# High weight tile times high and low activations in one 512-column matmul for the c gate, pooling input and branch gate jobs

## The edit

The jobs `c`, `u`, `ga`, `gp` and `gt` call `project_both` in place of `project`. It multiplies each high weight tile by the high and the low activations in one matmul of 512 columns. The result lies in two banks: the high x high part (`main_part`) in the first halves, and the rest (`cross_part`) in the second. ScalarE copies the cross part out, VectorE adds the main part, and for the gates ScalarE then takes the tanh of the sum in SBUF. The banks of each job are assigned by `banks_of`, and a job waits for the last users of its banks.

```diff
+def banks_of(job):
+    name, j = job
+    if name in ("c", "ga"):
+        return (0, 1)
+    if name in ("u", "gp", "gt"):
+        return (2 * (j % 2), 2 * (j % 2) + 1)
+    if name in ("x", "b"):
+        return (2 + (name == "b"),)
+    if name == "wa":
+        return (2 + j % 2,)
+    return (JOB[job] % 4,)
+
+LAST_USERS = {job: sorted({max(i for i in range(k) if b in banks_of(LAYER_JOBS[i])) for b in banks_of(job)})
+              for k, job in enumerate(LAYER_JOBS) if k >= 4 and job[0] not in ("wo", "gate", "up")}
...
 # TensorE
-                    elif k >= 4 and name != "wo" and LAYER_JOBS[k - 4][0] != "wo":
-                        pe.wait_ge(*release(LAYER_JOBS[k - 4], l))
-                    b = k % 4
+                    elif (name, j) in LAST_USERS:
+                        for user in LAST_USERS[name, j]:
+                            pe.wait_ge(*release(LAYER_JOBS[user], l))
+                    b = banks_of((name, j))[0]
...
+                    elif name in WIDE:
+                        mm = project_both(b, c)
                     else:
                         mm = project(b, c, h)
...
 # ScalarE
+                    if name in WIDE:
+                        act.wait_ge(job_done, l * NJOBS + k + 1)
+                        if name == "c":
+                            if j >= 1:
+                                act.wait_ge(dve_evac, l * len(DVE_JOBS) + dve_count(("x", j - 1)))
+                            to = stage
+                        elif name == "u":
+                            if j >= 1:
+                                act.wait_ge(pm_ready, l * 4 + j)
+                            to = padded[:, :, PADW:PADW + T]
+                        else:
+                            i = GATES.index((name, j))
+                            if i >= 4:
+                                act.wait_ge(*reader_of_gate(i - 4, l))
+                            to = sig[:, i % 4]
+                        act.copy(to, cross_part(b)).then_inc(wide_cross, 1)
+                        next_high((l, name, j))
+                        if name not in ("c", "u"):
+                            act.wait_ge(*release((name, j), l))
+                            act.activation(to, to, ACT.Tanh, scale=0.5).then_inc(tanh_ready, 1)
...
-                    elif name == "c":
...
-                        act.copy(stage, src).then_inc(act_evac, 1)
-                    elif name == "u":
...
-                        act.copy(padded[:, :, PADW:PADW + T], src).then_inc(act_evac, 1)
...
 # VectorE
+                    if name in WIDE:
+                        dve.wait_ge(wide_cross, wide_count((name, j), l))
+                        to = stage if name == "c" else padded[:, :, PADW:PADW + T] if name == "u" else sig[:, GATES.index((name, j)) % 4]
+                        dve.tensor_tensor(to, main_part(b), to, ALU.add).then_inc(dve_evac, 1)
+                        dve.wait_ge(*release((name, j), l))
...
                     elif name == "wa":
                         i = GATES.index(("ga", j))
-                        dve.wait_ge(act_evac, l * len(ACT_JOBS) + act_count(("ga", j)))
+                        dve.wait_ge(tanh_ready, tanh_count(("ga", j), l))
                         gated(merged[:, pair, :], sig[:, i % 4], src).then_inc(dve_evac, 1)
```

More of the change, by code:

```diff
@@ L74 @@
 JOB = {job: k for k, job in enumerate(LAYER_JOBS)}
-ACT_JOBS = [x for x in LAYER_JOBS if x[0] in ("q", "k", "v", "kd", "c", "u", "ga", "gp", "gt")]
-DVE_JOBS = [x for x in LAYER_JOBS if x[0] in ("x", "b", "wa", "wp", "wt", "gate", "up")]
+ACT_JOBS = [x for x in LAYER_JOBS if x[0] in ("q", "k", "v", "kd")]
+WIDE = ("c", "u", "ga", "gp", "gt")
+WIDE_JOBS = [x for x in LAYER_JOBS if x[0] in WIDE]
+DVE_JOBS = [x for x in LAYER_JOBS if x[0] in WIDE + ("x", "b", "wa", "wp", "wt", "gate", "up")]
 ATT_STEPS = UNITS1 + 3
+def banks_of(job):
[11 more added lines that the diff above has]
+              for k, job in enumerate(LAYER_JOBS) if k >= 4 and job[0] not in ("wo", "gate", "up")}
 ATT_EARLY = [JOB["c", 0] + i for i in (2, 3, 5, 6, 8, 9, 11)] + [JOB["ga", 0] + i for i in range(7)]
@@ L500, in bass_stack_kernel @@
         cross_out = sem("cross_out")
+        wide_cross = sem("wide_cross")
+        tanh_ready = sem("tanh_ready")
         conv_cross = sem("conv_cross")
@@ L516, in release, with wide_count, tanh_count @@
             return dve_evac, l * len(DVE_JOBS) + dve_count(job)
+        def wide_count(job, l):
+            return l * len(WIDE_JOBS) + WIDE_JOBS.index(job) + 1
+        def tanh_count(job, l):
+            return l * 12 + GATES.index(job) + 1
         def release2(job):
@@ L1396, in _ @@
                         next_high((l, "down", j - 2))
-                    src = halves(k % 4)
+                    b = banks_of((name, j))[0]
+                    src = halves(b)
                     if (l, name, j) == (0, "ga", 0):
@@ L1412, in _ @@
                             src = gate_sum
-                    if (name, j) in GATES:
+                    if name == "gate":
                         i = GATES.index((name, j))
@@ L1416, in _ @@
                             act.wait_ge(*reader_of_gate(i - 4, l))
-                        act.activation(sig[:, i % 4], src, ACT.Tanh, scale=0.5) \
-                            .then_inc(sig_ready if name == "gate" else act_evac, 1)
+                        act.activation(sig[:, i % 4], src, ACT.Tanh, scale=0.5).then_inc(sig_ready, 1)
                     elif name == "q":
@@ L1429, in _ @@
                         act.copy(v1, src).then_inc(act_evac, 1)
-                    elif name == "c":
-                        if j >= 1:
-                            act.wait_ge(dve_evac, l * len(DVE_JOBS) + dve_count(("x", j - 1)))
-                        act.copy(stage, src).then_inc(act_evac, 1)
-                    elif name == "u":
-                        if j >= 1:
-                            act.wait_ge(pm_ready, l * 4 + j)
-                        act.copy(padded[:, :, PADW:PADW + T], src).then_inc(act_evac, 1)
                     if name == "wo" and j == 1:
@@ L1454, in _ @@
                             next_high((l, "wp", 0))
-                    elif (name, j) not in (("wo", 1), ("wo", 3)) and name not in ("gate", "kd") and (l, name, j) not in AHEAD:
+                    elif (name, j) not in (("wo", 1), ("wo", 3)) and name not in ("gate", "kd") + WIDE and (l, name, j) not in AHEAD:
                         next_high((l, name, j))
@@ L1924, in _ @@
                     if name == "x":
-                        dve.wait_ge(act_evac, l * len(ACT_JOBS) + act_count(("c", j)))
                         dve.tensor_tensor(upad[:, :, 1:1 + T], src, stage, ALU.mult).then_inc(dve_evac, 1)
@@ L1945, in _ @@
                     elif name == "u":
-                        dve.wait_ge(act_evac, l * len(ACT_JOBS) + act_count(("u", j)))
                         if j >= 1:
@@ L1974, in _ @@
                         i = GATES.index(("gp", j))
-                        dve.wait_ge(act_evac, l * len(ACT_JOBS) + act_count(("gp", j)))
+                        dve.wait_ge(tanh_ready, tanh_count(("gp", j), l))
                         gated(tmp, sig[:, i % 4], src).then_inc(dve_evac, 1)
@@ L1989, in _ @@
                         i = GATES.index(("gt", j))
-                        dve.wait_ge(act_evac, l * len(ACT_JOBS) + act_count(("gt", j)))
+                        dve.wait_ge(tanh_ready, tanh_count(("gt", j), l))
                         gated(tmp, sig[:, i % 4], src).then_inc(dve_evac, 1)
```

## What the kernel has to compute

```python
def hybrid_layer(x, w_in, conv_w, w_a_out, w_pool, pool_scale, w_attn_out, sink, w_o, ...):
    h = rms_norm(x, g_mix)
    proj = h @ w_in
    b_a, c_a, x_a, u_p, q, k, v, ga, gp, gt = jnp.split(proj, split_points(), axis=-1)
    y_a = short_conv_mixer(b_a, c_a, x_a, conv_w, w_a_out)   # (b * conv3(c * x)) @ w_a_out
    y_p = multiscale_pool_mixer(u_p, w_pool, pool_scale)     # windows 2, 4, 8, 16
    y_t = windowed_gqa(q, k, v, rel_bias, sink) @ w_attn_out
    merged = jax.nn.sigmoid(ga) * y_a + jax.nn.sigmoid(gp) * y_p + jax.nn.sigmoid(gt) * y_t
    x = x + merged @ w_o
    h2 = rms_norm(x, g_ffn)
    gate, up = jnp.split(h2 @ w_gu, [D_FF], axis=-1)
    return x + (jax.nn.silu(gate) * up) @ w_down
```

## Where the time went without the edit

| | |
|---|---|
| measured time | 1364.51 us, median of 3 (1362.17 to 1364.66) |
| profiled execution, span | 1357.7 us |
| TensorE busy | 1325.6 us, 98% |
| weight loads busy | 1192.8 us, 88% |
| VectorE busy | 1041.0 us, 77% |
| ScalarE busy | 693.4 us, 51% |
| mean granted TensorE clock | 0.995 |
| chain that ended last | PE 89%, DVE 7%, ACT 2% |

### Its profile

How to read it: one execution, slowest core, us unless ns; L and a number is a source line. 1 busy time by engine, 2 the same in 40 slices (tenths; PEclk the granted TensorE clock), 3 DMA queues, 4 the chain that set the end, 5 groups by cost and what they waited for, 6 DMA issues and landing times.

```text
span 1357.7 us, 22568 instructions
## 1 busy us (share of the span) xinstructions
PE 1325.6 (98%) x8928; PEld 1192.8 (88%) x8928; DVE 1041.0 (77%) x1794; ACT 693.4 (51%) x1116; POOL 42.7 (3%) x80
## 2 busy tenths in 40 slices
PE   7999999999999999999999999999999998999998
PEld 6999899998888889999999988888879876888886
DVE  4487668786778784776677777788889887688888
ACT  5454544344444454444544354454457566655553
POOL 1000000000000000000000000000010000000000
PEclk9999999999999999999999999999999998999999
DMA  9965435563777665444344655777634503345551
GB/s 276 246 228 182 184 127 184 188 225 147 269 272 279 249 221 198 156 156 155 126 154 175 241 205 189 269 289 289 235 109 165 224 32 129 117 174 200 202 190 61
DMA packets 42147, 262.00 MB, mean 193 GB/s; under 512 B 5229, under 2 KB 5613, under 8 KB 14782
## 3 DMA queue, kind: packets, MB, share of 16 engines
q1 hardware_dynamic: 32688, 227.28, 47.1%
q0 software_dynamic: 9264, 33.24, 7.5%
q10 hardware_dynamic: 94, 0.07, 0.0%
HBM read 258.99 MB, written 1.58 MB: 192 GB/s over the span
## 4 chain that ended last, share of the span: by engine, by line
PE 89%; DVE 7%; ACT 2%; issue 1%; DMA 0%; SPq 0%; DVEq 0%; ACTq 0%
PE psum L703 25%; PE psum L723 15%; PE psum L709 12%; PE psum L820 11%; PE psum L729 8%; PE psum L768 5%; PE psum L794 2%; PE psum L775 2%; DVE split L1783 2%; PE psum L855 1%; PE psum L798 1%; PE psum L878 1%; PE psum L868 1%; PE psum L987 1%; DVE arena L1776 1%
## 5 line engine op out<-in xcount | busy, mean ns | idle before, releaser
L1783 DVE TENSOR_TENSOR split<-ring,split 128x1024 fp32r<-128x1024 f32 x406 | 480.1, 1221 | 106.5 <-ACT split L1295 105.5
L1295 ACT CAST split<-ring 128x1024 fp32r<-128x1024 f32 x405 | 405.6, 1049 | 172.4 <-PE psum L709 82.1
L703 PE MATMUL psum<-h,split 128*128 128x256 f32 x2176 | 275.5, 284 | 0.2 <-ACT split L1295 0.2
L703 PEld LDWEIGHTS psum<-h,split 128*128 128x128 f32 x2176 | 265.3, 192 | 9.5 <-issue 7.4
L723 PE MATMUL psum<-h,split 128*128 128x512 f32 x960 | 229.0, 390 | 0.7 <-ACT split L1295 0.7
L723 PEld LDWEIGHTS psum<-h,split 128*128 128x128 f32 x960 | 177.7, 188 | 36.4 <-DVE arena L2595 1.1
L820 PE MATMUL psum<-split,feed 128*128 128x512 f32 x792 | 186.1, 391 | 1.3 <-DVE feed L1783 0.7
L820 PEld LDWEIGHTS psum<-split,feed 128*128 128x128 f32 x792 | 146.6, 188 | 31.7 <-DVE split L1783 1.5
L709 PE MATMUL psum<-h,split 128*128 128x256 f32 x1088 | 142.0, 283 | 0.2 <-DVE split L1783 0.2
L709 PEld LDWEIGHTS psum<-h,split 128*128 128x128 f32 x1088 | 135.6, 192 | 0.4 <-DVE split L1783 0.4
L729 PEld LDWEIGHTS psum<-h,split 128*128 128x128 f32 x960 | 123.4, 191 | 4.8
(11 more groups left out here) (321 smaller groups left out, 1365.3 us busy)
## 6 DMA issues: line engine op xcount, KB each, us to landing
ring<-stream SPq DMA_DIRECT2D x213, 1024.0 KB, 4.9
arena<-ada POOLq DMA_DIRECT2D x48, 512.0 KB, 5.3
arena<-bias_by_distance POOLq DMA_DIRECT2D x8, 384.0 KB, 27.4
gain<-norm_rows POOLq DMA_DIRECT2D x4, 512.0 KB, 6.5
x<-x_in SPq DMA_DIRECT2D x2, 512.0 KB, 4.8
ring<-stream SPq DMA_DIRECT2D x2, 512.0 KB, 7.7
gain<-mod_rows POOLq DMA_DIRECT2D x2, 512.0 KB, 3.7
out<-x SPq DMA_DIRECT2D x4, 256.0 KB, 2.0
```

Of the source, the lines that this page charges most:

```text
L703: pe.matmul(to[m], w[0][:, at + k, cols[m]], rhs[:, part, at + k, :], start=m == parts[0] and k + part == 0, stop=False)
L1295: act.copy(split_of(x)[:, 0, n], ring[:, AT[x] % RING, n]).then_inc(wh_ready, 1)
L1783: return dve.tensor_tensor(out_, value, high.bitcast(F32), ALU.subtract)
```

## Timing with the edit

Change in run time: +0.53%.

The changed kernel took 1370.07 us (median; 1367.09 to 1371.69) against 1363.85 us of the kernel before on the same chip: ratio 1.0053, 95% interval 1.0036 to 1.007. It is slower by about 6.2 us. The profiled execution has a span of 1368.0 us, at a mean granted clock of 0.995 as before.

A forecast was written before the change was run, and what follows sets the result against it. TensorE, 98% busy, was taken to bound the kernel. A 9.4 us matmul gain less waits of 4, 1.5 and 1 us gave 2.9 us gained, so 1361.5 us, range 1356 to 1367.

The forecast's parts named there:

- list of waits: TensorE waits in both layers: about 4 us and 1.5 us for pooling, some 0.5 us per layer at the third branch's first gate.
- sum falls into idle time: In c and branch jobs the 0.69 us VectorE sum fits where VectorE waited 2.90 us for ScalarE's split.
- the second layer's pooling stage: Second layer's pooling jobs: waits of 1.5 us, since scores were read before the pooling gates there.
- The gain per job: Forty changed jobs on TensorE: each matmul pair 14.7 ns shorter, a job 0.235 us, all forty 9.4 us.
- The first layer's term: First layer's pooling jobs: VectorE sums delay low splits and score reading in the pooling gates, waits of about 4 us.
- a wait one stage earlier: Third branch's first gate waits for two pooling outputs in place of one, some 0.5 us per layer.
- the strongest way to the other side: Bank releases follow VectorE's order, lag reaches pooling gates and outputs in both layers: waits 13 us, 1368 us; slower 0.19.

## Afterwards

### Why the kernel became slower, and where the prediction went wrong

The main cause: the change takes 0.19 us per job from TensorE and gives VectorE a sum of 0.69 us per job, and in two places per layer TensorE waits for something that stands behind such a sum in VectorE's queue. These places are the pooling stage (from the first pooling input job to the first pooling output) and the first output of the third branch, which needs the attention output split into a high and a low part. With the pooling input and pooling gate jobs put back to 256 columns and the attention output split ahead of the third gate's sum, the kernel took 1357.78 us against 1362.15 us of the kernel before on the same chip (ratio 0.996, 0.9942 to 0.9978); with everything changed it was 1370.07 against 1363.85 us (ratio 1.0053). The forecast was a gain of 2.9 us, to 1361.5 us in a range from 1356 to 1367. The step that failed is its list of waits. It counted the third-branch gate jobs among those whose sum falls into idle time of VectorE and so had no term for the split of the attention output behind these sums, which cost 4.2 us, nor for the slower matmuls after that wait (1.4 us); and it put the second layer's pooling stage at 1.5 us where it cost 4.0.

1. **The gain per job was taken too large.** The prediction divided a group's busy time by its count (126.6 and 238.5 ns) and got 14.7 ns per pair, 9.4 us in all. In an undisturbed job the starts say it better: 32 matmuls of 256 columns took 3.84 us from start to start (189.96 to 193.80 us, kernel before), 16 of 512 columns 3.65 us (191.80 to 195.45 us, changed kernel). That is 120 against 228 ns, about 12 ns per pair, 0.19 us per job and 7.6 us for forty. A group's busy time holds the end of the last matmul of each batch, which overlaps the next group. The Trainium skill, TensorE: Matmul & The Clock Gate, section Back-to-back issue gap, gives an isolated gap of N / 2.4 + 2.5 ns, by which two gaps of 256 columns would exceed one of 512 by 2.5 ns only (an estimate from that page); the trace here shows about 12 ns, and it decides.

2. **The pooling stage: mechanism right, the second layer mis-sized.** The prediction said that VectorE has no idle time through the pooling jobs, so that every sum there delays the low splits and the score reading, for 4 us in the first layer and 1.5 us in the second. The stage grew from 51.71 to 54.46 us in the first layer and from 50.48 to 53.00 us in the second, 2.75 and 2.52 us, though its 8 jobs save 1.5 us of TensorE's time, so the waits cost 4.3 and 4.0 us. The first layer's term came out right, with some luck: the prediction took TensorE's pace as 6.1 us per job, by the same division as in point 1, where the starts give 5.76 us (189.96, 195.72, 201.48 us), and VectorE's as 7.0 to 7.5 us, where the starts of its low splits (199.72, 206.26, 213.28, 221.06 us) give 6.5, 7.0 and 7.8. The second's was too small: the prediction counted only that the score reads lie elsewhere there, but the waits for low splits come at two gates (up to 0.76 us each), and a wait for copied probabilities of 0.97 us follows. With the 16 pooling jobs put back the stage was 51.71 and 50.48 us, exactly as before the change; with the sums kept but 0.15 us long (two of 512 columns added) it was 51.81 and 50.38 us. So the sums' duration costs most of this. The other 1.6 and 1.4 us may come from the 0.15 us that is left or from the new order (ScalarE's copy, then the sum); that was not separated.

3. **A wait that the prediction didn't see: the attention output's split.** The prediction said that in the c and branch gate jobs the sum falls into idle time, by a wait of 2.90 us that VectorE had among the first-branch jobs. In the third branch idle time did not help: before, each split of the attention output for the third branch did not wait for the gate job of its own turn; the change put the gate's sum, and with it the wait for the gate's matmuls and ScalarE's copy, ahead of it on VectorE. VectorE takes up the split, which needs nothing of the gate, only behind the sum (sum at 276.40 us, split from 277.12 to 278.27 us, output at 278.38 us). TensorE's wait at the first third-branch output went from 0.52 to 2.64 us in both layers, and the stage up to it, from the first third-branch gate, grew by 1.36 us per layer where four jobs should save 0.76: 2.1 us lost in each, 4.2 us in all. The prediction had put a wait one stage earlier, at the first third-branch gate, for a bank that now waits for two pooling outputs, at 0.5 us per layer. That wait didn't appear: the stage between first pooling output and first third-branch gate was 6.95 us before and after in the first layer, 5.86 and 5.85 us in the second. Splitting ahead of the sum brought the wait at the first output to 0.79 us, and on one chip took 6.45 us off the kernel with narrow pooling jobs (1364.23 to 1357.78 us).

4. **Slower matmuls behind that wait.** After the 2.64 us of idle time the next 32 matmuls of 256 columns took 5.49 us in the first layer against 4.07 before, at a mean granted clock of 0.78 in the 6 us after 279 us, and the four outputs 24.52 against 23.11 us: 1.4 us more. In the second layer they took 4.07 us as before, at 1.00. The prediction had no such term.

5. **The sum, corrected:** 7.6 us gained, less 4.3 + 4.0 for the pooling stage, 4.2 for the split and 1.4 for the clock, is 6.3 us lost; measured were 6.2. That the two agree so well is in part luck, as point 6 shows. The c gate and first branch gate jobs did bring their share in the second layer, as predicted, since VectorE waited for ScalarE there: the part from first c job to first pooling input went from 140.21 to 138.78 us, 1.43 us for 8 jobs. The prediction named as the strongest way to the other side that bank releases hang on VectorE's order, its lag carries on into the pooling outputs, waits reach 13 us and the time is 1368 us. The size came out near it (13.9 us of waits and slower matmuls, 1370.07 us), but not by that way: the pooling outputs lost nothing, and 4.2 us of the waits sat at the split.

6. **What stays open.** The two profiled executions differ by 10.3 us, the measured times by 6.2. The profiled execution of the kernel before was a short one: if its time exceeded its span by 1.8 us, as in the changed kernel (1369.83 against 1368.0 us), it took about 1359.5 us (an estimate), where the measured ones lie between 1362.17 and 1364.66. In the first layer the first pooling input came 1.84 us later in the changed kernel's profile than in that of before, where eight jobs should have saved 1.5: 3.4 us that the sum of point 5 leaves out. The timeline of TensorE of the changed kernel has these waits there, at the first c job, the next job and a score product:

```profile
53.22 3.89 PE L751 MATMUL psum<-h,split 128*128 128x512 f32 x16 [1.17 <-ACT arena L1471]
...
59.75 4.09 PE L731 MATMUL psum<-h,split 128*128 128x256 f32 x32 [0.73 <-ACT arena L1478]
...
79.11 0.70 PE L883 MATMUL psum<-arena 64*128 64x256 f32 x4 [1.20 <-DVE small L1933]
```

The first two are for copies of `q` and `kd` results out of PSUM: by `banks_of` the first c job now needs the bank of the fourth q job too, and the x job behind it that of the first kd job, each one job later than before. Of three other runs with the same code there (pooling jobs narrow, both edits, sums of one column) none lost more than 0.8 us in one wait, while the run with the early split alone lost 1.27 and 1.44 us. In the two that lost, ScalarE had been waiting for weights to arrive by then (4.2, 4.2 and 4.1 us in a row from 39.8 us on in the changed kernel, where before it was 1.1, 1.7 and 2.2 us). What makes these arrivals vary, and what the new banks add to it, was not tried.

### What to carry to other kernels

A fused matmul that halves the instructions saves little on TensorE (12 of 240 ns per pair here) and has to pay for a sum elsewhere; here it paid where the engine that adds has idle time ahead of its next hand-over (c, first and third branch gate jobs, once nothing that TensorE needs stood behind the sum), and cost more than it saved where that engine runs without a gap (pooling jobs). When a result moves to an engine that takes its work in program order, look at everything that stands behind the new wait in that queue: here a split that TensorE needed, and that had not depended on the job at all, cost 2.1 us per layer, and moving it ahead of the wait cured that but for 0.3 us. Time a matmul by the distance of starts in an undisturbed job, not by a group's busy time over its count.

### What the runs showed of the hardware

Granted clock after a short idle time: in a kernel that else keeps TensorE busy, 2.63 to 2.64 us without matmuls came before a fall in five of six cases (two layers of three kernels). Windows of the changed kernel around both third-branch starts (the columns are busy time and instructions of PE, PEld, DVE, ACT and POOL, then granted clock, DMA share and GB/s):

```profile
275.00:279.00 4.00, 1.36 (x10) 1.19 (x9) 3.67 (x6) 3.01 (x4) 0.53 (x1) 0.90 0.72 246
279.00:285.00 6.00, 6.00 (x42) 6.00 (x42) 2.69 (x4) 0.00 (x0) 0.53 (x1) 0.78 0.79 294
285.00:292.00 7.00, 7.00 (x61) 7.00 (x60) 5.19 (x7) 2.36 (x3) 0.00 (x0) 1.00 0.24 80
...
771.00:777.00 6.00, 5.87 (x49) 5.90 (x50) 3.44 (x5) 0.54 (x2) 0.53 (x1) 1.00 0.84 291
```

The mean of 0.78 is a mix of the two levels, 1.2 and 2.4 GHz: part of these 6 us ran at half clock, and the 32 matmuls of 256 columns took 5.49 us. In the second layer of the same execution the same idle time of 2.64 us was followed by the full clock (1.00; 32 matmuls in 4.07 us). With narrow pooling jobs the clock fell in both layers (5.56 us for 32 matmuls twice, at 0.71 and 0.66 in windows of 5 us there), with the sums of one column too (5.51 and 5.56 us), and after 0.79 us of idle time it never did (4.06 to 4.07 us, four times in two runs). The Trainium skill, TensorE: Matmul & The Clock Gate, section What's actually happening, says that the throttled state is the default and activity releases it; the traces agree in that a gap in TensorE's work was followed by the lower level in five of six cases, for 1.4 to 1.5 us of lost time each. Why it was not in the sixth, these runs don't show.

A VectorE sum of a PSUM and an SBUF operand took 0.68 us for 512 columns and 0.15 us for 2.
